# Two layers and an MLP in float32r: seven half-size products in place of each down product, in three of four MLP blocks

**Profiler page.** The page is one execution under the profiler, slowest core; times in us unless marked ns, Lnnn a source line. Parts: engine busy times, 40 slices in busy tenths (PEclk is TensorE's granted clock), DMA queues, the critical chain, the costliest instruction groups (busy, mean ns, idle before and its releaser), DMA issues.

```text
span 1567.4 us, 19168 instructions
## 1 busy us (share of the span) xinstructions
PE 1527.0 (97%) x7086; PEld 1236.8 (79%) x7086; DVE 876.1 (56%) x1818; ACT 715.5 (46%) x1630; POOL 116.0 (7%) x121
## 2 busy tenths in 40 slices
PE   7999999999999999999999999999999999999998
PEld 6887778787897777777787877788778888888886
DVE  5467576465465566666466568564455444444344
ACT  6644353333355667666344444343344433324243
POOL 0200000000000003222000006100000000000001
PEclk9999999999999999999999999999999999999999
DMA  6522222323424222112133311233323333333332
GB/s 200 157 68 81 66 69 68 96 78 108 128 70 146 78 61 56 51 59 68 54 122 94 95 55 54 73 116 108 94 83 94 93 99 103 95 94 94 101 101 81
DMA packets 88636, 141.56 MB, mean 90 GB/s; under 512 B 6368, under 2 KB 36448, under 8 KB 88544
## 3 DMA queue, kind: packets, MB, share of 16 engines
q1 hardware_dynamic: 87824, 139.55, 29.5%
q10 hardware_dynamic: 720, 0.80, 0.2%
HBM read 138.23 MB, written 2.10 MB: 90 GB/s over the span
## 4 chain that ended last, share of the span: by engine, by line
PE 80%; DVE 8%; ACT 4%; issue 3%; POOL 2%; DMA 1%; ACTq 0%; SPq 0%; POOLq 0%; DVEq 0%
PE banks L1270 12%; PE banks L1272 12%; PE banks L1271 12%; PE banks L1275 10%; PE banks L1277 10%; PE banks L1276 10%; PE banks L1233 3%; DVE sb_w_split L1975 2%; ACT sb_junk L1540 2%; DVE sb_arena L1975 2%; PE banks L1395 1%; PE banks L1448 1%; DVE sb_arena L1984 1%; ACT sb_w_split L1572 1%; PE banks L1511 1%
## 5 line engine op out<-in xcount | busy, mean ns | idle before, releaser
L1975 DVE TENSOR_TENSOR sb_w_split<-sb_raw,sb_w_split 128x512 fp32r<-128x512 f32 (+4 forms) x530 | 328.7, 662 | 349.5 <-ACT sb_w_split L1572 349.1
L1572 ACT ACTIVATE sb_w_split<-sb_raw 128x512 fp32r<-128x512 f32 (+4 forms) x530 | 288.0, 592 | 399.3 <-PE banks L1272 195.9
L1270 PE MATMUL banks<-sb_actA,sb_w_split 128*128 128x512 f32 x672 | 277.4, 413 | 3.6 <-DVE sb_arena L1975 3.3
L1272 PE MATMUL banks<-sb_actA,sb_w_split 128*128 128x512 f32 x672 | 263.5, 392 | 0.0
L1271 PE MATMUL banks<-sb_actA,sb_w_split 128*128 128x512 f32 x672 | 262.7, 391 | 0.0
L1275 PE MATMUL banks<-sb_w_split,sb_actB 128*128 128x512 f32 (+2 forms) x464 | 181.6, 391 | 1.4 <-DVE sb_actB L1984 1.3
L1277 PE MATMUL banks<-sb_w_split,sb_actB 128*128 128x512 f32 (+2 forms) x464 | 175.9, 379 | 0.0
L1276 PE MATMUL banks<-sb_w_split,sb_actB 128*128 128x512 f32 (+2 forms) x464 | 175.6, 378 | 0.0
L1275 PE MATMUL banks<-sb_w_split,sb_actA 128*128 128x512 f32 (+1 forms) x384 | 152.7, 398 | 10.2 <-DVE sb_w_split L1975 8.4
L1270 PEld LDWEIGHTS banks<-sb_actA,sb_w_split 128*128 128x128 f32 x672 | 126.8, 189 | 33.3 <-issue 8.0
L1270 PE MATMUL banks<-sb_actB,sb_w_split 128*128 128x512 f32 (+1 forms) x384 | 149.5, 389 | 0.0
(11 more groups left out here) (223 smaller groups left out, 2064.7 us busy)
## 6 DMA issues: line engine op xcount, KB each, us to landing
sb_raw<-in_a_w_in SPq DMA_DIRECT2D x66, 256.0 KB, 3.0
sb_raw<-in_w_up SPq DMA_DIRECT2D x32, 512.0 KB, 3.7
sb_raw<-in_w_down SPq DMA_DIRECT2D x32, 512.0 KB, 3.8
sb_raw<-in_w_in SPq DMA_DIRECT2D x24, 512.0 KB, 3.6
sb_raw<-in_mem_w_kv SPq DMA_DIRECT2D x16, 512.0 KB, 3.9
sb_raw<-in_w_ckv SPq DMA_DIRECT2D x16, 512.0 KB, 3.8
sb_raw<-in_a_w_in SPq DMA_DIRECT2D x15, 512.0 KB, 3.7
sb_raw<-in_a_w_out SPq DMA_DIRECT2D x12, 512.0 KB, 3.8
```

What stands on the lines that cost most here:

```text
L1270: pe.op.matmul(out, hi[:, cs], x.hi(k), start=i == 0, stop=False)
L1272: t = pe.op.matmul(out, lo[:, cs], x.hi(k), start=False, stop=last_i)
L1572: act.op.activation(hi[:, cs], raw[:, cs], ACT.Copy).then_inc(act.mark(m("w_hi"), 2 * n + part + 1), 1)
L1975: dve.op.tensor_tensor(out, a, b, op).then_inc(dve.mark(*mark) if mark else dve.tick(), 1)
```

**Starting point.**

| | us |
|---|---|
| median of three runs | 1570.36 (1571.49, 1570.36, 1564.15) |
| the profiled execution's own time | 1569.22 |
| its span (first to last instruction) | 1567.4 |
| mean granted clock of PE in it | 0.996 |

**Reference program.**

```python
x = x + mixed @ w_out[l]                       # end of layer C, mixed: [512, 1024]
hc = rms_norm(x, g_cross[l])                   # start of layer D
...
hm = rms_norm(x, g_mlp[l])                     # layer E
x = x + jnp.square(jax.nn.relu(hm @ w_up[l])) @ w_down[l]     # w_up [1024, 4096], w_down [4096, 1024]
return rms_norm(x, g_final)
```

**Modification.**

**MLP.** In blocks 0, 1 and 2 the down product becomes seven products of a Strassen-Winograd scheme. With f (512 tokens x 1024 features) cut into 2x2 blocks f00, f01 (tokens 0 to 255), f10, f11, and the block's weights into quarters W00, W01, W10, W11 of 512x512, each of the seven has 256 tokens, k = 512 and 512 columns: P1 = f00 W00, P2 = f01 W10, and five of sums of f blocks and sums of quarters. The results are added to or subtracted from x_tok and from `first_sum` (`LANDS`: P1, Q5 and Q7 land in two places, the others in one). The order is P1, Q5, P2, P6, Q7, Q3, N4, two chunks each, in token form, two banks each out of eight.

The weights are no longer fetched by chunk: `fetchR` brings four quarters of 1 MB, and W00 a second time (quarter 4). The sums of quarters are made by transfers that add to what lies in SBUF (`tsum`, issued by POOL, 512 KB each, eight per block): quarter 4 becomes W00 + W01 (Q5), then + W11 (P6), then + W10 (N4), each after the split of the one before has read it; quarter 1 becomes W01 + W11 (Q7). Their splits are one 128x1024 operation on ACT and one on DVE, in place of two halves each.

The sums of f blocks are made by DVE (`s1`, `ssum`), the high and low parts of the seven left operands by `g` steps (ACT, then DVE; two per product). For this the up products take features 256 at a time from two places (tiles 0, 1, 4, 5, then 2, 3, 6, 7), each chunk in two transfers, and the norm's factor is applied at the eviction of up: DVE computes max(psum, 0) * row "e", with the row made by the `nrow` step (four transposes, an ACT copy); `esum` is gone. Only two buffers hold relu's results, so an eviction waits for the square two before it. Block 3 keeps the two down products, with k tiles in the order 0, 1, 4, 5, 2, 3, 6, 7, and three `fix` steps (two DVE sums each) that add `first_sum` to x_tok.

**Layer C.** `EARLY` keeps outB only: preC1 is gone, outC0 and then a whole outC1 follow gC0.

```diff
-EARLY = {"outB": 2, "outC": 1}
+EARLY = {"outB": 2}
+P1, Q5, P6, P2, Q7, Q3, N4 = range(7)
+LAST = 3
+WINO_ORDER = (P1, Q5, P2, P6, Q7, Q3, N4)
+WEIGHT = {P1: 0, Q5: 4, P6: 4, N4: 4, Q7: 1, P2: 2, Q3: 3}
+ADDED = {Q5: 1, P6: 3, Q7: 3, N4: 2}
...
-            add(f"up{b}{g}", ("w_up",), D_MODEL, [(b * D_MODEL + g * 512, 512)], "feature", "hE", "relu")
...
+            add(f"up{b}{g}", ("w_up",), D_MODEL, [(b * D_MODEL + g * 256 + c, 256) for c in (0, 512)], "feature", "hE", "relu")
...
+        for i in range(7) if b < LAST else ():
+            add(f"wn{b}{i}", None, 512, [(0, 512)], "token", f"F{b}{i}", "wn" if len(LANDS[i]) == 1 else "wn2",
+                tokens=SEQ // 2)
...
-    p.product("preC1", first=False)
-    p.product("outC0")
+    p.product("outC0", first=False)
     p.product("outC1")
...
+        p.soon.extend([[("tsum", b, Q5, 0)], [("tsum", b, Q5, 1)]])
+        p.product(f"up{b}0", [("nrow", "e")], into=banks(4) if b else (0, 1, 2, 3),
+                  tail=lambda j: [("relu", b, up_tile(0, j))])
+        late = [[("fetchR", b, i)] if b else [] for i in (1, 3)]
+        p.soon.extend([[("g", b, P1, 0)] + late[0], [("s1", b, 0), ("g", b, P2, 0)], [("g", b, Q5, 0)], [("ssum", b, 3, 0), ("g", b, N4, 0)],
+                       [("ssum", b, 2, 0)] + late[1], [("g", b, Q7, 0)], [("g", b, P6, 0), ("ssum", b, 4, 0)], [("tsum", b, Q7, 0)]])
+        p.product(f"up{b}1", into=banks(4) if b else (0, 1, 2, 3),
+                  tail=lambda j: [("relu", b, up_tile(1, j))] + ([("g", b, P1, 1)] if j == 1 else []))
...
+        work = {P1: [[("tsum", b, Q7, 1), ("s1", b, 1)], [("g", b, Q3, 0), ("tsum", b, P6, 0)], [("g", b, Q5, 1)], [("tsum", b, P6, 1)]],
+                Q5: [[("g", b, P2, 1)], [("ssum", b, 2, 1)], [], []],
+                P2: [[("g", b, P6, 1)], [("ssum", b, 3, 1)], [("tsum", b, N4, 0)], []],
+                P6: [[("g", b, Q7, 1), ("tsum", b, N4, 1)], [("ssum", b, 4, 1)], [], []],
+                Q7: [[("g", b, Q3, 1)], [], [], []], Q3: [[("g", b, N4, 1)]], N4: []}
+        for i in WINO_ORDER:
+            p.soon.extend(work[i])
+            p.product(f"wn{b}{i}", into=banks(2))
...
+                if i in ADDED:
+                    act.wait_ge(m(f"dma_sum{i}{c}"), 16 * (b + 1))
+                else:
+                    act.wait_ge(m(f"dma_quarter{WEIGHT[i]}"), 16 * (b + 1))
+                act.wait_ge(*m.chunk_done(n - SPLIT_SLOTS))
+                act.op.activation(hi, raw, ACT.Copy).then_inc(act.mark(m("w_hi"), 2 * n + 2), 2)
...
+    if kind == "up" and (name[-2] != "0" or 4 * q + j >= 2):
+        n = 8 * int(name[-2]) + 4 * q + j - 2
+        return [m.at("rl_sq", ("relu", n // 8, up_tile(n // 4 % 2, n % 4)))]
...
-                scalar(v.relu[:, 4 * int(name[-1]) + j, :], src, 0.0, ALU.max, empty, place.after)
+                dve.wait_ge(*m.emptied(("nrow", "e")))
+                fused(v.relu[:, j % 2, :], src, 0.0, ALU.max, v.row["e"], ALU.mult, empty, place.after)
...
+        elif kind == "tsum":
+            b, i, c = a
+            if i in (Q7, Q5):
+                pool.wait_ge(m(f"dma_quarter{WEIGHT[i]}"), 16 * (b + 1))
+            else:
+                pool.wait_ge(*m.wino_split(b, {P6: Q5, N4: P6}[i], c))
...
+            pool.op.dma_start(v.wino_weight(i, c), v.io["w_down"][r0:r0 + 256, c0:c0 + 512].rearrange("(k p) n -> p k n", p=P),
+                              accum_op=ALU.add).then_inc(m(f"dma_sum{i}{c}"), 16)
```

More of the change, by code:

```diff
@@ L412, in need, with product @@
                 self.force(step)
-    def product(self, name, before_ev=(), soon=None, into=None, first=True, tail=None):
+    def product(self, name, before_ev=(), soon=None, into=None, first=True, tail=None, whole=False):
         pr = PRODUCTS[name]
@@ L419, in product @@
         ks, i, n_j = k_tiles(name), 0, n_out(name)
-        spans = [(c,) for c in range(len(pr.order))] if tail is None else [(0,), tuple(range(1, len(pr.order)))]
+        spans = [(0,), tuple(range(1, len(pr.order)))] if whole else [(c,) for c in range(len(pr.order))]
         for span in spans:
@@ L789, in order_of_work @@
     p.put(("load_g",))
-    p.side(0, [("sqp", "e", 7)], lag=0)
-    p.side(0, (), ("nsq", "e"), ("esum",), lag=4000)
+    scales(0, "e", after=[("sqp", "e", 7)])
     for j in range(TT):
         for g in range(2):
-            p.side(0, (), ("xt", j, g))
-    for b in range(4):
[L796 to L800, removed]
+            p.side(0, (), ("xt", j, g), lag=1300)
@@ L1185, in raw_total, with wino_split @@
     def raw_total(self, n):
-        return 16 * sum(len(PRODUCTS[self.plan.chunks[m][0]].parts) for m in range(n % RAW_SLOTS, n + 1, RAW_SLOTS))
+        return 16 * sum(len(PRODUCTS[self.plan.chunks[m][0]].parts) for m in range(n % RAW_SLOTS, n + 1, RAW_SLOTS)
+                        if not is_wino(self.plan.chunks[m][0]))
+    def wino_split(self, b, i, c):
+        return self("w_lo"), 2 * self.plan.chunk_of[f"wn{b}{i}", c] + 2
 class Stream:
@@ L1910, in scalar_program @@
             b, k = a
[L1911 to L1921, removed]
+            g, j = k % 4 // 2, k % 2 + 2 * (k // 4)
+            act.wait_ge(*m.evicted(f"up{b}{g}", j))
+            act.op.activation(v.f_plain[:, k, :], v.relu[:, j % 2, :], ACT.Square).then_inc(act.mark(*m.at("rl_sq", step)), 1)
+        elif kind == "y3":
+            k = a[0]
+            act.wait_ge(*m.at("rl_sq", ("relu", LAST, k)))
+            act.op.activation(v.src[f"f{LAST}"].hi(k), v.f_plain[:, k, :], ACT.Copy).then_inc(act.mark(*m.at("y_hi", step)), 1)
+        elif kind == "g":
+            b, i, hp = a
+            if i == Q5:
+                act.wait_ge(*m.at("s_one", ("s1", b, hp)))
+            elif i in (P6, Q3, Q7):
+                act.wait_ge(*m.at("s_sum", ("ssum", b, {P6: 2, Q3: 4, Q7: 3}[i], hp)))
+            else:
+                act.wait_ge(*m.at("rl_sq", ("relu", b, (0 if i == P1 else 4) + 2 * hp + 1)))
+            act.op.activation(v.wino_part(i, 0, hp), v.wino_source(i, hp), ACT.Copy, scale=-1.0 if i == N4 else 1.0
+                              ).then_inc(act.mark(*m.at("y_hi", step)), 1)
 def evict_waits(m, name, j):
@@ L2125, in vector_program @@
                 src, place, empty = bank(mm, j)
-                dve.wait_ge(*m.emptied(("xt", j, half)))
-                dve.wait_ge(*m.at("r2", ("esum",)))
+                if half == 0 and j < 2:
+                    dve.wait_ge(*m.evicted(f"wn{LAST - 1}{P2}", j))
+                else:
+                    dve.wait_ge(*m.at("fixed", ("fix", {(1, 0): 0, (1, 1): 1, (0, 1): 2}[half, j // 2])))
                 x = v.x_tok[:, j, half * 512:(half + 1) * 512]
-                fused(x, src, v.stat("r2", TT)[:, j:j + 1], ALU.mult, x, ALU.add, empty, place.after)
+                tensor(x, x, src, ALU.add, empty, place.after)
+            elif pr.ev in ("wn", "wn2"):
+                b, i = int(name[2]), int(name[3])
+                src, place, empty = bank(mm, j)
+                for b0, i0 in landed_before(b, i):
+                    if b0 >= 0:
+                        dve.wait_ge(*m.evicted(f"wn{b0}{i0}", j))
+                for n, (home, rows, half, op) in enumerate(LANDS[i]):
+                    done = place.after - len(LANDS[i]) + 1 + n
+                    if home == "x":
+                        if b == 0:
+                            dve.wait_ge(*m.emptied(("xt", 2 * rows + j, half)))
+                        x = v.x_tok[:, 2 * rows + j, half * 512:(half + 1) * 512]
+                        tensor(x, x, src, op, empty, done)
+                    elif i == P1 and b == 0:
+                        scalar(v.first_sum[:, j, :], src, -1.0, ALU.mult, empty, done)
+                    else:
+                        x = v.first_sum[:, j, :]
+                        tensor(x, x, src, op, empty, done)
             elif ev == "res":
```

184 lines of the change are left out of this document (153 added, 31 removed).

**Predicted.** PE was taken to bound the kernel, busy in 97% of the span. The terms -16.3 - 4.0 + 0.4 + 10.2 = -9.7 against the profiled 1569.22 us gave 1559.5 us, range 1548 to 1572.

**After the run.** Change in run time: -0.55%.

The changed kernel takes **1559.27 us**, median of five runs (1558.76 to 1561.29); the kernel before took 1568.85 in five runs beside it (1564.15 to 1571.49). The ratio is 0.9945, interval 0.9927 to 0.9964: 0.55% less. The forecast was 1559.5.

The account below looks back on a forecast made before the run.

Parts of the forecast that it names:

- MLP entry: At the first up product, four added transposes for row "e" cost about two slots, +0.4 us.
- DVE's lateness: In the seven products of blocks 0 to 2, PE waits for late DVE work: 3.4 us per block, +10.2 us.
- Part 1: Down products of blocks 0 to 2: 168 matmuls instead of 192 at an unchanged slot of 0.2267 us, -16.3 us.
- Part 2: Start of layer D: without layer C's early part, PE's 2.99 us wait shrinks to 0.4 and slow slots go, -4.0 us.
- Part 3: MLP entry: row "e" adds four transposes, +0.4 us, and moves the first up eviction from 1227.24 to about 1229.
- Part 4: Seven products: DVE and ACT work fits on average but starts late, 3.4 us lost per block, +10.2, bounds nothing and twice that.
- Part 5: Accumulating transfers in the MLP take 6.8 us each, landing before ACT needs P6's sum at 17.1 us; cost nothing.
- The holding cover: Rival, chance 0.14: in the seven products ACT and DVE keep up and PE loses nothing, 1549.3 us.
- The doubled loss: Rival, 0.21: DVE's MLP loss doubles through slowed clock (4.2 us per block) and POOL blocking DVE (5.2); 1569, no change.
- The late sums: Rival, 0.13: transfers over 9.7 us stop PE in blocks 0 to 2, each microsecond beyond costs 3; slower than 1578.2.

Follow-up runs that it names:

- f3: The changed kernel with layer C's early part (preC1) put back, the MLP as changed; 1563.22 us, ratio 0.9965.
- f4: The kernel before with layer C's early part alone taken out; 1564.28 us, ratio 0.9975.
- f1: The changed kernel without the accumulating transfers, the splits waiting for the quarters alone; 1557.92 us, ratio 0.9936.
- e3: The changed kernel with P6's first part and one sum a chunk earlier at the end of up, and Q3's low part moved from P1 to Q7; 1549.78 us.
- e1: The changed kernel with P6's first part and one sum taken one chunk earlier at the end of up; 1552.76 us, ratio 0.9908.
- e4: The changed kernel with N4's and Q7's low parts moved into the last chunk of up, ahead of P6's; 1562.87 us, ratio 0.9971.
- f2: The changed kernel with P6's sums also waiting in POOL for the split of P2, one product later; 1573.32 us, ratio 1.0029.
- e2: The changed kernel with Q3's low part moved from P1 to Q7; 1557.64 us, ratio 0.9947.

**Why the prediction was right.**

By terms, the change of the profiled spans (1567.4 to 1559.5):

| term | predicted | measured | read from |
|---|---|---|---|
| fewer matmuls | -16.3 | -16.3 | slot unchanged: 192 matmuls in 43.52 us |
| layer C | -4.0 | -3.7 | ckD0's start to ckD1's, 39.44 to 35.75; f3 39.51, f4 35.78 |
| MLP entry | +0.4 | +0.4 | the first up pair, 48.26 to 48.67 |
| DVE's lateness | +10.2 | +10.15 | 41.49 + 41.46 + 41.44 less 3 x 38.09 |
| transfers | 0 | 0 | f1 |

The measured terms add up to -9.4, where -9.7 was forecast. Between the starts the change is 9.2: yC's first 13 us took 0.4 longer, and some 0.2 were gained elsewhere. The profiled spans differ by 7.9 only, as the changed kernel's profiled execution reaches yC 1.3 us later, ahead of any edit. The medians differ by 9.6. So the sum was right to a few tenths, but that the forecast lies 0.2 us from the median is partly luck: it was counted from one execution (1569.22), and five runs of the kernel before spread over 7 us.

**Part 1** is plain counting. **Part 2**: the wait and the seven slow slots both went; 0.85 us of waiting stayed where 0.4 was left for it. **Part 3**: the first up eviction came 21.3 us after up00's start (1227.04) instead of 19.4, and PE did not wait.

**Part 4** was the step with room to fail, between nothing and 20 us, and it was right place by place: 0.4, 1.55, 0.2, 0.8 and 0.45 foretold, 0.42, 1.37, 0.17, 0.78 and 0.36 found. It was right because it followed the order of the two queues instruction by instruction: Q5's low split was put at 7.4 us after P1's start, and it ended at 7.1 (1260.31 + 1.23 - 1254.42). The average, 34.6 us of work in 38.1, says that all of it fits, and e3 shows that it does, in another order. e1 and e4 show that the order is the cause: each moves two 0.6 us operations to another chunk of up, with ACT's part, and the stage by -2.5 and +1.2 us.

**Part 5**: the issue was put at 7.4 and came at 7.5 (1261.90); 6.8 us were taken for a transfer and the median is 6.2; ACT took the sum at 13.5, 3.6 us ahead of the deadline of 17.1, and f2 found a cover of 3.6. The prediction had said that ACT would stand at that wait and that nothing would come of it: ACT stands 2.09 us, and f1, without the wait, gains nothing. The Trainium skill, "Collectives: The Full Stack", section "The bandwidth ceiling: the fold count and why AG ≠ RS ≠ AR", was cited for half the rate when a DMA engine adds; the page has it for the ring steps of a collective. Twice the plain 3.8 us would be 7.6, an estimate by that page. The trace shows 6.2, 1.6 times the plain transfer and not twice, and the measurement decides.

**The rivals.** The holding cover would have been right for the order of e3 (1549.3 foretold, 1549.78 measured), not for this one. The doubled loss falls in both halves: the clock stayed full in the MLP, no wait being longer than 1.13 us, and POOL's issues cost DVE nothing (f1). Its premise was also weaker than it looked: the kernel before waits 2.21 us at 228.93 as well as at 364.64, and the clock fell behind the second only (last section). The Trainium skill, "SBUF — State Buffer", section "Who interferes with whom", says that a DVE instruction with two SBUF inputs contends with a GpSimd instruction that reads SBUF, not with one that only writes it. f1 agrees if an issue of POOL only writes, which no run here shows by itself (DVE busy 36.33 us without the issues, 36.26 with them). The late sums did not come, but f2 shows that they were a real mechanism, 3.6 us away: one wait more on POOL, 6.6 us, and the kernel is slower than before. There the prediction's price of 3 us for each microsecond beyond the cover was too low: some 3 us beyond it in each block cost 4.6, 4.8 and 6.0 us in the three, because the clock falls too.

**What to carry to other kernels.**

When an edit gives an engine that feeds PE twice the work, the busy share does not tell the loss: 87% lost 3.4 us per block, 89% in another order 0.25. Write out the in-order queue from the last point where it waits, with one duration for each entry, and look for an entry that is not urgent and waits for another engine in front of one that is. A transfer under such a stage should be judged by its deadline (here 3.6 us of cover), and two kernels by the time between two starts around the edit: in the MLP that repeats to 0.05 us (41.44 to 41.49 for the same seven products in three kernels), where whole runs of one kernel differ by up to 7.

**What was not expected of the hardware.**

Work that is the same in two kernels took different times ahead of the change: in the ten profiled runs yC starts between 984.9 (e4) and 989.3 us (e1, e2). Part of it is the clock. Two windows of the changed kernel, and the same two of e4:

```profile
220.00:240.00 20.00, 17.79 (x69) 13.00 (x68) 11.00 (x28) 9.11 (x19) 0.00 (x0) 0.91 0.23 68
360.00:380.00 20.00, 17.79 (x69) 12.69 (x68) 11.15 (x26) 8.53 (x16) 0.00 (x0) 0.91 0.37 122
```
```profile
220.00:240.00 20.00, 17.79 (x77) 13.22 (x76) 11.10 (x29) 9.35 (x20) 0.00 (x0) 1.00 0.24 72
360.00:380.00 20.00, 17.79 (x80) 13.35 (x79) 11.73 (x29) 9.14 (x19) 0.00 (x0) 1.00 0.45 158
```

The same two windows of the kernel before, one at each level:

```profile
220.00:240.00 20.00, 17.79 (x78) 13.28 (x77) 10.79 (x28) 9.73 (x20) 0.00 (x0) 1.00 0.22 66
360.00:380.00 20.00, 17.79 (x69) 12.54 (x68) 10.59 (x26) 7.65 (x17) 0.00 (x0) 0.91 0.44 150
```

PE is busy 17.79 us in all six, but with a mean granted clock of 0.91, part of the window at the lower of its two levels, 69 matmul records pass instead of 77 to 80. In each of these windows PE waits once for 2.21 us for DVE, in all kernels alike, and the clock falls behind that wait in one execution and not in another: of the ten profiled runs in four at the first place and in eight at the second. What decides is not shown by any run here. The price can be read behind the wait: the next 20 matmuls take 6.79 us in the changed kernel and 5.16 in e4 at the first place, 7.19 and 5.51 at the second. A wait of that length can thus cost nothing more or 1.6 to 1.7 us more, and a median over runs holds both.
